# Order of work at three places: roots behind evictions, residual rows ahead, forms ahead of the addition

## The edit

In the first pass, ScalarE's root of a tile's statistics and VectorE's shift behind it move from ahead of the evictions of a slot to behind them. In attention, ScalarE's four norm pieces go from chunks 14, 16, 18, 20 to 12, 13, 15, 16; SyncE stores x1 in two halves of 1024 columns and issues that store, and the residual load behind it, ahead of the modulation rows of the block; and four conversions move from the blocks of jobs to the loads of modulation halves 12 to 15, with one conversion instead of two in blocks 10, 12, 14 and 16. In the first FFN group, the last three forms of a quadruple go ahead of the addition from PSUM.

```diff
--- before.py
+++ after.py
@@ -1300,14 +1300,14 @@
                 for f in range(N_F1):
                     if F_AT[f] == n:
                         act_front_p1(e, f)
-                for f in range(N_F1):
-                    if F_ST[f] + 1 == n:
-                        act_front_root(e, f)
                 if 0 <= n < N_PG:
                     act_consume(e, n)
                 for u in range(N_UN):
                     if UN[u]["n"] == n - 3:
                         act_unit_out(e, u)
+                for f in range(N_F1):
+                    if F_ST[f] + 1 == n:
+                        act_front_root(e, f)
                 for u in range(N_UN):
                     if UN[u]["n"] == n - 1:
                         act_unit_root(e, u)
@@ -1368,8 +1368,8 @@
                         act_reciprocal(e, a[0], a[1], 7)
                 if j >= 0 and c == 2:
                     act_ln_root(e, j)
-                if j >= 0 and c in (14, 16, 18, 20):
-                    p = (c - 14) // 2
+                if j >= 0 and c in (12, 13, 15, 16):
+                    p = (12, 13, 15, 16).index(c)
                     act_ln_piece(e, j, xr(j)[:, p * 512:(p + 1) * 512])
             act_values_out(e, N_B - 1)
 
@@ -1425,7 +1425,7 @@
             for gq in range(8):
                 act_relu0(e, 0, gq)
             for i in range(4):
-                e.wait_ge(d_x1[i], 16 * X_BUF.count(i))
+                e.wait_ge(d_x1[i], 32 * X_BUF.count(i))
             e.wait_ge(s_oe, 4 * N_JOB)
             for d in range(2):
                 for h in (1, 0):
@@ -1746,9 +1746,6 @@
                 for f in range(N_F1):
                     if F_AT[f] == n:
                         dve_front_p1(e, f)
-                for f in range(N_F1):
-                    if F_ST[f] + 1 == n:
-                        dve_front_shift(e, f)
                 if 0 <= n < N_PG:
                     if PG[n]["kind"] == "fold":
                         w = PG[n]["w"]
@@ -1756,6 +1753,9 @@
                         e.tensor_copy(out=W5[:, P0 + w // 16, w % 16, :], in_=PSB[2 + n % 3]).then_inc(s_wf, 1)
                     elif "u" in PG[n]:
                         dve_unit_read(e, PG[n]["u"])
+                for f in range(N_F1):
+                    if F_ST[f] + 1 == n:
+                        dve_front_shift(e, f)
                 for u in range(N_UN):
                     if UN[u]["n"] == n - 1:
                         dve_unit_end(e, u)
@@ -1982,10 +1982,10 @@
                 for d in range(2):
                     for kb in range(2):
                         dve_form_b(e, c, d, kb, 0)
+                        dve_form_b(e, c, d, kb, 1)
                         if c == 1 and kb == 1:
                             dve_add0(e, d, 1 - d)
                             dve_front2(e, 0, 2 + d, 4 * (1 - d) + 2)
-                        dve_form_b(e, c, d, kb, 1)
                         if c == 1 and kb == 0:
                             dve_front2_stats(e, 0, 2 + d)
                     if c == 1:
@@ -2283,16 +2283,21 @@
             for ds in range(4):
                 e.dma_start(out=wo[:, ds, :, :], in_=wslab(w_out, ds * 512)).then_inc(d_wo[ds], 16)
                 load_mod(e, 8 + ds)
-            load_mod(e, 12)
-            for h in range(13, 16):
+            k = N_CONV1
+            for h, n in ((12, 1), (13, 2), (14, 0), (15, 1)):
                 load_mod(e, h)
+                for _ in range(n):
+                    load_conv(e, k)
+                    k += 1
 
             for z in range(11):
                 for y in range(2):
                     e.wait_ge(s_S, U_BEG[JOB_B0 + z] + (4, 22)[y])
                     if z < 8:
                         load_mod(e, 16 + 2 * z + y)
-                    load_conv(e, N_CONV1 + 2 * z + y)
+                    if y == 0 or z % 2 == 0 or z >= 9:
+                        load_conv(e, k)
+                        k += 1
 
         def pool_tail(e):
             for j in range(TAIL[0] - 1, N_JOB):
@@ -2502,15 +2507,16 @@
 
         def sp_residual(e, j):
             if X_USE[j] >= 1:
-                e.wait_ge(d_x1[X_BUF[j]], 16 * X_USE[j])
+                e.wait_ge(d_x1[X_BUF[j]], 32 * X_USE[j])
             T = JOBS[j]
             src = xs[T * 128:(T + 1) * 128, :] if T < 16 else xp[(T - 16) * 128:(T - 15) * 128, :]
             e.dma_start(out=xr(j), in_=src).then_inc(d_xl[X_BUF[j]], 16)
 
         def sp_x1(e, j):
             r = JOBS[j] * 128
-            e.wait_ge(s_lo, 4 * (j + 1))
-            e.dma_start(out=x1s[r:r + 128, :], in_=xr(j)).then_inc(d_x1[X_BUF[j]], 16)
+            for z in range(2):
+                e.wait_ge(s_lo, 4 * j + 2 * z + 2)
+                e.dma_start(out=x1s[r:r + 128, 1024 * z:1024 * (z + 1)], in_=xr(j)[:, 1024 * z:1024 * (z + 1)]).then_inc(d_x1[X_BUF[j]], 16)
 
         def sp_brow(e, v):
             if v >= 4:
@@ -2542,6 +2548,9 @@
                         sp_mix_load(e, 0)
                 if j >= 1:
                     sp_mix_load(e, j + 1)
+                if j >= 1:
+                    sp_x1(e, j - 1)
+                    sp_residual(e, j + 1)
                 for _, kind, a in TASKS[b]:
                     if kind == "mod" and a % 8 == 7:
                         v = 2 + a // 8
@@ -2567,9 +2576,6 @@
                 if b == 18:
                     e.wait_ge(s_mh, 31)
                     e.dma_start(out=gate1[1], in_=modr[1:2, 8 * 512:12 * 512].to_broadcast([128, D])).then_inc(d_g1, 16)
-                if j >= 1:
-                    sp_x1(e, j - 1)
-                    sp_residual(e, j + 1)
                 if b + 3 < N_B:
                     e.wait_ge(s_S, U_BEG[b + 1])
                     sp_queries(e, b + 3)
@@ -2604,15 +2610,15 @@
                     else:
                         e.wait_ge(s_mh, 32)
                         for i in range(2):
-                            e.wait_ge(d_x1[i], 16 * 2)
+                            e.wait_ge(d_x1[i], 32 * 2)
                     e.dma_start(out=xf, in_=x1s[st * 128:(st + 1) * 128, :]).then_inc(d_xf0, 16)
                 if 2 <= st <= 4:
                     sp_half(e, st - 2)
                 if st == 5:
-                    e.wait_ge(d_x1[2], 16)
+                    e.wait_ge(d_x1[2], 32)
                     sp_half(e, 3)
                 if st == 6:
-                    e.wait_ge(d_x1[3], 16)
+                    e.wait_ge(d_x1[3], 32)
                     sp_half(e, 4)
                 if j == N_JOB - 1:
                     break
```

## The computation

```
u    = layernorm(x) * (1 + scale1) + shift1
q, k, v, p = split(u @ w_in)                  # q, k RMS-normed per head; rotary on latent tokens
attn = softmax(q k^T / sqrt(128)) v           # latent tokens: all context and latent keys
pool = pool_mixer(p) @ w_pool * pool_scale
x1   = layernorm(alpha * x + gate1 * (concat(attn, pool) @ w_out)) * ln1_g + ln1_b
u2   = layernorm(x1) * (1 + scale2) + shift2
x2   = layernorm(alpha * x1 + gate2 * (relu(u2 @ w_ff1)^2 @ w_ff2)) * ln2_g + ln2_b
shift, scale, gate (1 and 2) = silu(c) @ w_mod + b_mod
```

## Baseline

| what | value |
| --- | --- |
| time, median of 3 | 3904.8 us |
| profiled execution, its own time | 3905.5 us |
| span of its slowest core | 3904.0 us |
| TensorE busy | 3585.7 us (92%) |
| VectorE, ScalarE busy | 1720.0 and 1663.1 us |
| 400 to 600 us (first pass): TensorE busy, granted clock | 185.45 us, 0.98 |
| 800 to 1000 us (attention): TensorE busy, clock, DMA share | 187.30 us, 1.00, 0.61 |
| 1000 to 1200 us: the same | 193.32 us, 1.00, 1.02 |
| 1200 to 1400 us: the same | 174.54 us, 0.94, 1.02 |
| 1400 to 1600 us: the same | 158.23 us, 0.90, 0.87 |
| one x1 store and the residual load behind it, at 1226.60 us | 19.55 and 18.57 us |

### Its profile

One profiled execution on the slowest core, in us unless ns is written; L12 is line 12 of the kernel. 1 busy time (PEld: TensorE's weight loads), 2 busy tenths in 40 slices (PEclk: granted clock), 3 DMA queues, 4 the chain that ended last, 5 costly groups with the idle time before them and its releaser, 6 DMA issues.

```text
span 3904.0 us, 62472 instructions; the slowest of 8 cores (3866.2 to 3904.0 us)
## 1 busy us (share of the span) xinstructions
PE 3585.7 (92%) x21869; PEld 1931.8 (49%) x21869; DVE 1720.0 (44%) x2784; ACT 1663.1 (43%) x2761; POOL 558.8 (14%) x462
## 2 busy tenths in 40 slices
PE   3788999999998887999999989999999999999996
PEld 3334444333333332344444475757676666667663
DVE  4367766111232222268435373356335542555246
ACT  3246776888776665732112032232223231323120
POOL 0001110100000000056000133003200230023003
PEclk8889999999999998999999999999999999999998
DMA  9948887993999998756997779688877887788876
GB/s 179 198 94 150 171 159 125 167 150 71 138 155 142 146 136 118 140 213 238 295 281 259 259 257 323 243 280 301 307 264 261 292 305 266 269 313 284 288 251 234
DMA packets 253077, 851.36 MB, mean 218 GB/s; under 512 B 55992, under 2 KB 152728, under 8 KB 170984
## 3 DMA queue, kind: packets, MB, share of 16 engines
q1 hardware_dynamic: 145672, 649.00, 49.3%
q0 software_dynamic: 107104, 198.37, 32.0%
HBM read 875.74 MB, written 176.23 MB: 269 GB/s over the span
## 4 chain that ended last, share of the span: by engine, by line
PE 71%; DMA 9%; DVE 8%; ACT 6%; issue 4%; POOL 1%; another core or an unknown queue 0%; SPq 0%; DVEq 0%; ACTq 0%; POOLq 0%
PE ps L1093 20%; PE ps L1129 15%; PE ps L850 6%; PE ps L997 6%; PE ps L1023 5%; PE ps L899 5%; PE ps L866 5%; PE ps L745 2%; DVE big L1541 2%; PE ps L874 2%; DMA big<-wsc 2%; DMA big<-x1s 2%; ACT big L1363 2%; DMA big<-xs 1%; PE ps L731 1%
## 5 line engine op out<-in xcount | busy, mean ns | idle before, releaser
L1093 PE MATMUL ps<-big 128*128 128x256 bf16 x7168 | 787.7, 273 | 12.0 <-DMA big<-wsc 12.0
L1129 PE MATMUL ps<-big 128*128 128x512 bf16 x3584 | 787.6, 381 | 11.2 <-DMA big<-wsc 5.3
L1093 PEld LDWEIGHTS ps<-big 128*128 128x128 bf16 x7168 | 702.4, 98 | 98.1 <-issue 12.3
L1363 ACT ACTIVATE big<-ps,big 128x1024 bf16<-128x1024 f32 x584 | 631.1, 1113 | 187.7 <-PE ps L850 184.7
L1129 PEld LDWEIGHTS ps<-big 128*128 128x128 bf16 x3584 | 351.1, 98 | 436.5 <-issue 27.6
L850 PE MATMUL ps<-big 128*128 128x512 bf16 x1168 | 354.4, 385 | 59.6 <-ACT big L1363 57.8
L866 PE MATMUL ps<-big 128*128 128x512 bf16 x1168 | 352.3, 384 | 6.6 <-ACT big L1342 6.4
L745 PE MATMUL ps<-big 128*128 128x512 bf16 x1504 | 346.5, 385 | 0.2
L899 PE MATMUL ps<-big 128*128 128x512 bf16 x1280 | 311.6, 384 | 8.9 <-DVE big L1810 8.9
L2100 DVE TENSOR_TENSOR big<-ps,big 128x512 f32<-128x512 f32 x188 | 119.4, 685 | 442.8 <-PE ps L1129 395.5
L1023 PE MATMUL ps<-big 128*128 128x512 bf16 x1024 | 223.4, 381 | 7.5 <-DMA big<-wsc 7.5
(11 more groups left out here) (186 smaller groups left out, 3711.0 us busy)
## 6 DMA issues: line engine op xcount, KB each, us to landing
big<-wsc SPq DMA_DIRECT2D x256, 1024.0 KB, 8.2
big<-wts SPq DMA_DIRECT2D x192, 1024.0 KB, 7.4
wsc<-w_ff POOLq DMA_DIRECT2D x32, 2048.0 KB, 43.4
big<-xs SPq DMA_DIRECT2D x48, 1024.0 KB, 12.2
wts<-big SPq DMA_DIRECT2D x48, 1024.0 KB, 7.9
big<-x1s POOLq DMA_DIRECT2D x36, 1024.0 KB, 9.5
big<-w_mod POOLq DMA_DIRECT2D x32, 1024.0 KB, 23.6
x1s<-big SPq DMA_DIRECT2D x20, 1024.0 KB, 9.7
```

Of the source, the lines that this page charges most:

```text
L1093: x = e.matmul(o, lhsT=w[:, kc, j * 128:(j + 1) * 128], rhs=uq[U_SIDE[q]][:, kc, :], start=(q in ("P1", "P2", "P4", "P5") and j % 2 == 0 a ...
L1129: x = e.matmul(PSB[bank], lhsT=hq[H_SIDE[q]][:, 8 * kb + kc, t * 128:(t + 1) * 128], rhs=w[:, kc, :], start=(q in ("P1", "P2", "P5", "P4") ...
L1363: e.activation(out=PTe[i % 4], in_=ps2(2 * (i % 2)), func=AF.Exp, bias=ebias[:, 0:1], scale=ATT_SCALE).then_inc(s_ex, 1)
```

## A guess before measuring

The prediction took TensorE, busy 92% of the span, as the bound, with only its idle time and the lower clock after it to win. 22 + 35 + 13 = 70 us off 3904.8 gave about 3835 us, range 3803 to 3876.

## Measured

Change in run time: -2.5%.

The changed kernel takes 3806.77 us (median of 4 runs, 3804.89 to 3807.15). Its ratio to the kernel before is 0.9749, with a 95% interval of 0.973 to 0.9768, so 2.5% faster. Some executions of the kernel before and of the experiments were disturbed (the highest of before is 4340.19 us); the ratios here leave those out, and so do the times given for the experiments, each the median of the others. The ratio of an experiment is against executions of the kernel before taken beside it, which took 3904.19 to 3930.5 us for the first four experiments and 3896.98 to 3904.27 for the last two. Lengths of stretches and blocks come from the one profiled execution of each kernel.

A forecast was written before the change was run, and what follows sets the result against it.

The forecast's parts named there:

- all three places: First pass, last part of attention and first FFN group, where TensorE stands still: 22, 35 and 13 us to be won.
- the sum, 70 us: Whole kernel: 22 + 35 + 13 = 70 us off 3904.8, about 3835 us.
- the order of the reasons: Attention: earlier store and residual load named first, then four of 22 conversions leaving the stretch; together some 35 us.
- 22 us forecast: First pass: copy and evictions ahead of the root win 22 of 31.8 us that head transposes wait.
- The term: First pass: 22 of the 26.8 + 5.0 us that transposes of normed heads wait for the copy freeing their bank.
- 35 us forecast: Attention, last part: some 35 of 68.7 us of TensorE waits should go, the regained clock with it.
- just miss the next job, so a few us suffice: Attention: store and load take about 20 us each, so starting the load slightly earlier ends the waits.
- still behind conversions: Attention: what remains of the 68.7 us is short waits of exponentials and weights behind conversions.
- 68.7 us of waits: Attention, last part: TensorE waits 40.0 us on exponentials and 28.7 us on modulation weights.
- 13 us forecast: First FFN group: forms first free ring slots earlier, winning 13 us of load waits of 12.0 and 7.5 us.
- the next wait: First FFN group: the tokens' own forms may become the next wait, so only 13 us were taken.
- The way to the other side: Attention: moved conversions delay modulation loads, earlier pieces hold up exponentials, 1 to 3 us in 20 blocks; about 3910 us.

The follow-up runs named there:

- the first four experiments: Changed kernel with attention part, conversions, or store-and-load order put back: 3874.4, 3870.9, 3820.7 us; kernel before with only the four conversions moved: 3853.4 us.
- the last two: Changed kernel with four conversions taken from blocks 18 and 19 instead: 3844.2 us; changed kernel with only two of the four moved: 3832.8 us.
- the experiment without it: Kernel before with the four conversions moved and nothing else of the change: 3853.4 us, ratio 0.9844.

## Review

### Why the prediction was right, and which of its steps were off

The forecast was 3835 us, 3803 to 3876, with 0.62 on a change within 2% and 0.37 on more. The kernel takes 3806.8 us, inside the range near its lower end, and 2.5% faster, the less likely of the two. The direction and all three places were right; the sum, 70 us, was too small: the spans lost 91.5 us on the mean of the cores, and the time, which goes by the slowest core of each run, 98 us. In attention the order of the reasons was wrong, and in the first pass the size came close partly by luck.

**The main cause.** From block 9 of attention on, GpSimd's queue carried 22 conversions of FFN weights (2 MB each, f32 to bf16, DRAM to DRAM) beside the output projection; four of them left that stretch. With these four put back and all else as changed, attention took 948.9 us in place of 893.4, and 949.8 before the change; the kernel took 3870.9 us. With these four moved and nothing else, attention took 904.1 us and the kernel 3853.4. So 46 to 56 us of the gain hang on them. What they removed is a backlog: before, a conversion issued in block 9 landed after 31 us, one of block 13 after 78 and one of block 16 after 96 us, on the mean of the cores; after, the highest mean of the eleven blocks was 51 us.

**First pass: 22 us forecast, 17.8 measured.** The prediction took 22 of the 31.8 us that the transposes of heads waited for a copy. ScalarE's wait for the statistics of a tile, ahead of its evictions, fell from 86.2 to 45.4 us on core 4 and the pass by 17.8 us on the mean. Of the transposes' wait 21.6 us stand there after: the 26.8 us for the copy of the keys' heads went, but the wait for that of the queries' heads grew from 5.0 to 21.6 us. So on core 4, where the pass fell by 21.1 us, only 10.2 us are this wait, and 8.5 us are busy time of the same matmuls (391.68 to 383.24 us), as the granted clock rose from 0.98 to 0.99. The term counted the wait alone; that it came near is luck, since the clock, which it left out, gave almost as much. What the prediction left out: the start of the kernel takes 263.9 us in place of 261.6. Every kernel with the root behind the evictions showed 262.9 to 264.8 us, and the experiment without it 262.5, so 1 to 2 us may be the price of that order where little work covers it; this is close to the scatter.

**Attention: 35 us forecast, 56.4 measured, and 3.6 in its tail.** This is the term that was mis-sized, and the reason given first for it was the smaller one. The prediction said that the store of x1 and the load of residual rows behind it "just miss the next job, so a few us suffice", and put their earlier issue first. The runs show the opposite order. With ScalarE's norm pieces earlier, the store in halves and store and load ahead of the modulation rows, but the conversions left in place, attention took 948.9 us, no less than the 946.5 with none of these. Blocks of 58.5 us stretched to 66 to 83 us because the transfers had become long, most of all late in the stretch: before the change the mix store, the x1 store and the residual load in front of block 17 took 30, 21 and 32 us in a row, and 12, 18 and 11 us after. Putting the store and the load back behind the modulation rows cost 9.0 us of attention once the conversions were moved, nearly all in block 14.

The prediction kept some waits for weights "still behind conversions". They went wholly: 14.1 us on the mean of the cores before, none after, as the landing of a modulation load fell from 63.1 to 32.7 us. And it took 35 of 68.7 us of waits with the clock included; the clock alone gave 12.4 us on core 4, where the same 4528 matmuls were busy for 869.2 us before and 856.9 after, at a mean granted clock of 0.96 and 1.00. Between 1200 and 1600 us TensorE stood idle six times for 3.5 to 17.2 us, and inside each of these six the granted clock fell from the upper level, 2.4 GHz, to the lower, 1.2 GHz. The Trainium skill (TensorE: Matmul & The Clock Gate, "What's actually happening") says that the array is at the lower level by default and that activity releases it; this case's traces agree, with 64.9 us at the lower level in that stretch before and none after.

That conversions on GpSimd's queue lengthen loads on SyncE's shows in the residual rows: 18.6 us to landing before, 12.5 after, 21.9 with the conversions put back (median, 1180 to 1560 us, on one core of each). The Trainium skill (DMA: Bandwidth & Descriptors, "Rules for kernel authors") says that transfers issued from different engines run on the same 16 DMA engines and interleave. These numbers agree with it.

**First FFN group: 13 us forecast, 16.2 measured** (6.9 in the group, 9.3 behind it). The waits of 12.0 and 7.5 us for weights are gone, since the forms, the sums and differences of weight blocks, no longer stand behind the addition and the slots are loaded again earlier: the load that TensorE waited 12.0 us for was issued 2 us after the first matmul of the later groups before, and is issued 15.6 us ahead of it now. As the prediction feared, the next wait came forward: TensorE waits 4.3 us in the first block of the later groups for a difference of weight blocks that VectorE makes right behind the tokens' forms. With attention as before and the other two places changed, this place still gave 13.9 us.

**The way to the other side did not come.** The conversions put among the early modulation loads were feared to delay those; that stretch, from the first score to the first job, went from 254.6 to 255.5 us, and no wait for modulation weights is left. The earlier norm pieces were feared to hold up exponentials; blocks 9 to 12 took 58.5 to 58.8 us before and 58.5 to 59.2 after.

**Still open.** With four conversions taken from the last two blocks of attention, and not from every second one in the middle, attention took 925.5 us: 32 us more than the change, 23 less than with none moved. That the place matters is shown; why the backlog then shrank before the last blocks is not. What the earlier pieces and the halves are worth by themselves was not measured; with the conversions alone attention took 904.1 us, and with pieces and halves and the two other places added 902.4, so these two traces leave about 1.7 us for both. The 12.4 us of the clock are part of attention's gain and not apart from it.

### What to carry to other kernels

When loads miss their deadline late in a long stretch and not early in it (blocks of 58.5 us for five blocks, then 67 to 85), look at the time from issue to landing block by block, and at what shares the DMA engines, before you reorder issues: a time that grows while the work still runs at its pace (31 to 78 us here) is a backlog. Here the reordering gave nothing until 4 of 22 bulk transfers had moved to a stretch with a DMA share of 0.61, which became 0.9 us longer. Then bring the issue forward in the one block that still misses. Count a stall of the bound engine as more than its wait: 68.6 us came back on core 4 where 56.3 were idle time.

### What the hardware showed that was not expected

The time to landing is far from proportional to the volume. Moving 4 of 22 conversions out took the median of those issued from 1180 to 1560 us from 92.8 to 39.7 us, and the first two moved brought more (38.0 us of attention) than the next two (17.5 us). The stretch they went to, 800 to 1000 us, went from a DMA share of 0.61 to 0.98, and TensorE was busy 187.14 us there, against 187.30: a window whose DMA engines look full need not cost anything. The two worst windows before had a share of 1.02 and 0.87, so the share did not tell them apart from it; the time to landing did.
